# The second vector of the first modulation: from VectorE to TensorE, with a sixth row buffer

### Which function is being tuned?

```python
c_act = jax.nn.silu(c)                                  # c: (1, 1024)
for layer in range(DEPTH):
    mod = c_act @ ada_w[layer] + ada_b[layer]           # ada_w[layer]: (1024, 6 * 1024)
    sh1, sc1, g1, sh2, sc2, g2 = [m[:, None, :] for m in jnp.split(mod, 6, axis=-1)]
    hmix = rmsnorm(x, norm_mix[layer]) * (1.0 + sc1) + sh1
    ...
    y = hgrn2_mixer(hmix, hg_w_in[j], ...)              # begins with hmix @ w_in
    x = x + g1 * y
    ...
```

### Which lines change?

The first vector stays as it was. The second is multiplied on TensorE: each landed row block is the stationary side, its column of `silu(c)` the moving side, in eight products of one column each, and the eight blocks add up in one PSUM bank. The products stand between the square sums of the norm (blocks 8 to 12) and behind them (13 to 15). The accumulator of the second vector in SBUF becomes a sixth row buffer, so six blocks are asked for at once, and the small vectors' loads are issued behind the sixth. Blocks 14 and 15 wait for TensorE's use of blocks 8 and 9 instead of VectorE's. The fillers are 2, 2 and 6 instead of 12 and 5.

```diff
--- before.py
+++ after.py
@@ -21,7 +21,7 @@
 NEG = -1e30
 RAW = 4
 SPL = 2
-FIRST = 5
+FIRST = 6
 UP_GROUPS = KF // 2
 
 LN_EXP = 6
@@ -180,7 +180,7 @@
         self.ps = nc.alloc_psum_tensor("ps", [P, 8, S], F32)
         self.eps, self.lb, self.oml = self.small[:, 0:1], self.small[:, 8:16], self.small[:, 16:24]
         self.mod_rows = sb("mod_rows", [P, 1024], at=self.h_at)
-        self.first = [self.m_raw[0][:, :], self.m_raw[1][:, :]] + [self.m_acc[:, k, :] for k in (2, 3, 4)]
+        self.first = [self.m_raw[0][:, :], self.m_raw[1][:, :]] + [self.m_acc[:, k, :] for k in (2, 3, 4, 1)]
         self.ident, self.ones = (self.const[:, o:o + w] for o, w in (self.const_at[n] for n in ("ident", "ones")))
 
         self.xin = sb("xin", [P, TT, D], at=ar)
@@ -581,7 +581,7 @@
                 if tile:
                     nc.sync.dma_start(K.rows[first:first + n, tile, :], src).then_inc(*K.rows_landed.more("all"))
         if u >= FIRST:
-            sp.wait_ge(*K["mod_ready"].at(("first", u - FIRST)))
+            sp.wait_ge(*K["mod_ready" if u - FIRST < KD else "mod_summed"].at(("first", u - FIRST)))
         nc.sync.dma_start(K.first[u % FIRST], K.io["ada_w"][0, u % KD * P:(u % KD + 1) * P, u // KD * D:(u // KD + 1) * D]) \
             .then_inc(*K.first_landed[u % FIRST].up(u, 16))
         if u == 2 * KD - 4:
@@ -655,12 +655,28 @@
     for tile in range(1, len(K.vec_rows)):
         turn_rows(tile)
     pe.wait_ge(*K["x_in"].at(KD - 1))
-    tensor_norm_rest(K, "first", 0)
+    pe.wait_ge(*K["small_act"].at("c"))
+    for kt in norm_order("first"):
+        tensor_square_sum(K, "first", kt)
+        if 1 <= kt < 6:
+            tensor_first_mod(K, KD + kt - 1)
+        if kt == 4:
+            pe.wait_ge(*K["mod_ready"].at(("first", KD - 1)))
+            tensor_mod_columns(K, (0, 0), 0, 4)
     pe.wait_ge(*K["vec_copied"].at(3))
-    for part in range(2):
-        pe.wait_ge(*K["mod_ready"].at(("first", 8 * part + 7)))
-        tensor_mod_columns(K, (0, part), part, 4 + part)
-        tensor_stay_busy(K, 12 if part == 0 else 5, 7)
+    for u in range(KD + 5, 2 * KD):
+        tensor_first_mod(K, u)
+        tensor_stay_busy(K, 2 if u < 2 * KD - 1 else 6, 7)
+
+
+def tensor_first_mod(K, u):
+
+    kt = u - KD
+    K.pe.wait_ge(*K.first_landed[u % FIRST].at(u))
+    for n in range(KD):
+        ins = K.nc.tensor.matmul(K.ps[:, 3, n:n + 1], K.first[u % FIRST][:, n * P:(n + 1) * P], K.cvec[:, kt:kt + 1],
+                                 start=kt == n == 0, stop=kt == KD - 1, skip_group_check=True)
+    ins.then_inc(*K["mod_summed"].up(("first", u) if kt < KD - 1 else (0, 1)))
 
 
 def tensor_mod_columns(K, part, slot, bank):
@@ -2301,9 +2317,9 @@
     nc.vector.tensor_tensor(e0, l0, mx, ALU.subtract)
     nc.vector.tensor_tensor(e1, l1, mx, ALU.subtract).then_inc(*K["small_vec"].up("lb_less"))
     dve.wait_ge(*K["small_act"].at("c"))
-    for u in range(2 * KD):
-        part, kt, slot = u // KD, u % KD, u % FIRST
-        acc, c = K.m_acc[:, part, :], K.cvec[:, kt:kt + 1]
+    for kt in range(KD):
+        u, slot = kt, kt % FIRST
+        acc, c = K.m_acc[:, 0, :], K.cvec[:, kt:kt + 1]
         dve.wait_ge(*K.first_landed[slot].at(u))
         if kt == 0:
             ins = nc.vector.tensor_scalar(acc, K.first[slot], c, None, ALU.mult)
@@ -2311,13 +2327,11 @@
             dve.wait_ge(*K["mod_ready"].at(("first", u - 1)))
             ins = nc.vector.scalar_tensor_tensor(acc, K.first[slot], c, acc, ALU.mult, ALU.add)
         ins.then_inc(*K["mod_ready"].up(("first", u)))
-        if u == KD - 1:
-            for tile in range(1, len(K.vec_rows)):
-                keep_rows(tile)
-        elif u == KD + 4:
-            vector_mod_add(K, 0, 0, 4)
+    for tile in range(1, len(K.vec_rows)):
+        keep_rows(tile)
+    vector_mod_add(K, 0, 0, 4)
     vector_split(K, 0)
-    vector_mod_add(K, 0, 1, 5)
+    vector_mod_add(K, 0, 1, 3)
     vector_scales(K, 0, 1, "norm_mix")
     vector_norm_apply(K, "first", "hg_in", lambda kt: K.mod[:, 0, 1, kt:kt + 1], lambda kt: K.mod[:, 0, 0, kt:kt + 1], "ms01")
     dve.wait_ge(*K["small_act"].at("lb"))
```

### Where does the old version spend its time?

The page is one execution under the profiler, slowest core; times in us unless marked ns, Lnnn a source line. Parts: engine busy times, 40 slices in busy tenths (PEclk is TensorE's granted clock), DMA queues, the critical chain, the costliest instruction groups (busy, mean ns, idle before and its releaser), DMA issues.

```text
span 2322.5 us, 33905 instructions
## 1 busy us (share of the span) xinstructions
PE 2276.6 (98%) x13709; PEld 1982.2 (85%) x13709; DVE 1630.0 (70%) x2087; ACT 1049.5 (45%) x1515; POOL 667.5 (29%) x587
## 2 busy tenths in 40 slices
PE   7999999999999999999999999999999999999999
PEld 5888977999887877777999888999888777899987
DVE  6655757988786446736988756988555984788844
ACT  4322244555333447834555445444344363544442
POOL 0111532333122028822333010333010771133200
PEclk9999999999999999999999999999999999999999
DMA  8665025776574320015775525676233212677422
GB/s 293 189 199 164 1 91 142 187 182 154 180 229 141 100 67 1 1 55 145 176 179 147 163 91 163 164 183 153 84 106 93 82 37 73 183 179 179 113 91 82
DMA packets 224083, 304.44 MB, mean 131 GB/s; under 512 B 14314, under 2 KB 165415, under 8 KB 223927
## 3 DMA queue, kind: packets, MB, share of 16 engines
q1 hardware_dynamic: 172980, 219.79, 29.3%
q0 software_dynamic: 50640, 82.29, 17.3%
q10 hardware_dynamic: 306, 0.19, 0.0%
HBM read 300.13 MB, written 2.10 MB: 130 GB/s over the span
## 4 chain that ended last, share of the span: by engine, by line
PE 82%; DVE 9%; POOL 3%; issue 2%; ACT 2%; DMA 1%; ACTq 0%; DVEq 0%; POOLq 0%
PE ps L728 45%; PE ps L1133 10%; PE ps L1135 10%; PE ps L1134 10%; DVE w_lo L2245 2%; DVE dsa_mask L2969 1%; POOL hg_k L3269 1%; PE ps L1259 1%; POOL nsa_p L3359 1%; PE ps L1275 1%; DVE small L2967 1%; DMA m_raw<-in_ada_w 1%; PE ps L700 1%; ACT w_hi L1587 1%; PE ps L669 1%
## 5 line engine op out<-in xcount | busy, mean ns | idle before, releaser
L2245 DVE TENSOR_TENSOR w_lo<-w_raw,w_hi 128x1024 fp32r<-128x1024 f32 (+1 forms) x466 | 650.1, 1396 | 506.4 <-ACT w_hi L1587 505.2
L1587 ACT ACTIVATE w_hi<-w_raw 128x1024 fp32r<-128x1024 f32 (+1 forms) x472 | 495.8, 1051 | 991.3 <-PE ps L728 647.3
L1133 PE MATMUL ps<-feat_t,w_hi 128*128 128x256 f32 x1152 | 326.5, 283 | 3.1 <-DVE hid L2667 2.2
L1134 PE MATMUL ps<-feat_t,w_hi 128*128 128x256 f32 x1152 | 326.0, 283 | 0.0
L1135 PE MATMUL ps<-feat_t,w_lo 128*128 128x256 f32 x1152 | 326.0, 283 | 0.0
L3193 POOL TENSOR_TENSOR w_raw<-w_raw,w_raw 128x1024 f32<-128x1024 f32 x72 | 178.6, 2480 | 457.2 <-DVE w_lo L2245 457.2
L728 PE MATMUL ps<-h_hi,w_hi 128*128 128x512 f32 (+1 forms) x776 | 306.1, 394 | 3.1 <-DVE w_lo L2245 1.6
L728 PE MATMUL ps<-h_hi,w_lo 128*128 128x512 f32 (+1 forms) x776 | 302.2, 389 | 0.0
L728 PE MATMUL ps<-h_lo,w_hi 128*128 128x512 f32 (+1 forms) x776 | 302.1, 389 | 0.0
L1133 PE MATMUL ps<-h_hi,w_hi 128*128 128x256 f32 x864 | 244.9, 283 | 1.9 <-DVE w_lo L2245 1.9
L728 PE MATMUL ps<-ring_hi,w_hi 128*128 128x512 f32 x616 | 242.3, 393 | 3.3 <-DVE ring_lo L2696 3.3
(11 more groups left out here) (436 smaller groups left out, 4194.7 us busy)
## 6 DMA issues: line engine op xcount, KB each, us to landing
w_raw<-in_ffn_w_up SPq DMA_DIRECT2D x126, 512.0 KB, 6.4
w_raw<-in_ffn_w_down SPq DMA_DIRECT2D x176, 256.0 KB, 3.4
w_raw<-in_ffn_w_up POOLq DMA_DIRECT2D x72, 512.0 KB, 7.5
m_raw<-in_ada_w POOLq DMA_DIRECT2D x61, 512.0 KB, 4.6
w_raw<-in_ffn_w_gate SPq DMA_DIRECT2D x54, 512.0 KB, 5.7
w_raw<-in_hg_w_in SPq DMA_DIRECT2D x64, 256.0 KB, 3.1
w_raw<-in_ffn_w_up SPq DMA_DIRECT2D x48, 256.0 KB, 3.0
w_raw<-in_nsa_w_in SPq DMA_DIRECT2D x40, 256.0 KB, 2.9
```

The source lines that it names most:

```text
L1133: K.nc.tensor.matmul(out, hi[:, w], m_hi, start=opens and kt == f == 0, stop=False, skip_group_check=True)
L1134: K.nc.tensor.matmul(out, hi[:, w], m_lo, start=False, stop=False, skip_group_check=True)
L1587: K.nc.scalar.activation(K.half(K.hi(u), width), K.half(K.raw(u), width), ACT.Copy) \
L2245: K.nc.vector.tensor_tensor(K.half(K.lo(u), width), K.half(K.raw(u), width), hi, ALU.subtract) \
```

### What were the times without the change?

| | before |
|---|---|
| time, median of 3 | 2322.08 us (2321.72 to 2323.26) |
| profiled execution, its own time | 2323.76 us |
| span of that profile | 2322.5 us |
| TensorE busy | 2276.6 us, 98% |
| VectorE busy | 1630.0 us, 70% |
| ScalarE busy | 1049.5 us, 45% |
| GpSimd busy | 667.5 us, 29% |

### Faster or slower?

Change in run time: +1.1%.

| | before | after |
|---|---|---|
| time, median | 2321.90 us (2321.48 to 2323.26) | 2348.22 us (2343.89 to 2352.58) |
| ratio | | 1.0109, 95% interval 1.0097 to 1.0121 |
| span of the profile | 2322.5 us | 2351.3 us |
| first real product (`h_hi`, `w_hi`) in the timeline | 40.13 us | 72.73 us |

The kernel is slower by 26.3 us. The forecast had the direction, not the size (7 us). The four executions of the changed kernel fall in two pairs, 2343.9 and 2352.5 us; the profile is of one of the slower pair, so its times lie some 4 us above the median.

The account below looks back on a forecast made before the run. The prediction took TensorE's line of square sums, column products and fillers to bound the start: first real product near 47.2 instead of 40.3 us, about 7 us later, so 2322 + 7 = 2329 us, range 2325.5 to 2331.5.

Parts of the forecast that it names:

- The length of the line: TensorE's work behind the turned small vectors: eight square sums, nine groups, four fillers, 25.6 us, ending at 44.4 us.
- The step that failed: TensorE's line and six fillers summed at full clock: 1.84 us a group, 25.6 us, then 2.7 us of fillers.
- The price of a group at full clock: Eight column products on TensorE: 1.84 us whatever the right side, paced by 16 weight loads of about 0.117 us.
- the start of the line: Turning of the small vectors on TensorE: 17.5 us before, about 1.3 us later behind a sixth block, so 18.8 us.
- VectorE's last wait for a block: Start of the kernel, bound by row block arrival up to about 33 us: VectorE's last wait put at 7.29 us.
- The other side: Groups reading a fresh block hide weight loads, take 1 us or less; line keeps up, 2320 us; faster given 0.08.
- The passage to the end: From the first real product TensorE is busy without a break, so the delay of about 7 us reaches the end.

### Why the prediction had the direction and missed the size

**The main cause.** The change puts eight groups of one-column products into one line on TensorE, and this line, not the arrival of the row blocks, then sets when the first projection can begin. With those products in it the line also runs at a TensorE clock of 1.2 GHz, which nearly doubles it. Of the 26.3 us, some 10 are the length of the line at full clock and some 16 the low clock. Both parts are shown:

- *The length of the line.* With the column products replaced by the same number of microseconds in wide passes (which leaves the weighting by `silu(c)` out), the clock was full, the line took 25.5 us, the first real product came at 46.8 instead of 40.1 us, and the kernel took 2332.2 us, 9.9 us more than the kernel before beside it (2322.4 us). The prediction counted eight square sums, nine groups of 1.84 us and four fillers, 25.6 us, and the first product at 47.2 us. For full clock that sum came out, in part by luck: the nine groups, eight of them in wide form, took 15.4 us and not 16.6, and the square sums 8.4 us and not 7.2, since the first two of them ran mostly at the low clock.
- *The low clock.* In the changed kernel the same line took 47.65 us. Set against the run with wide passes, the first product is 25.9 us later (72.73 against 46.82 us): 22.1 us in the line, 2.4 us in the fillers behind it (4.97 against 2.58 us), 1.4 us because the small vectors were turned later in that execution. The whole kernel is 16 us slower than the wide-pass one (2348.2 against 2332.2 us by the medians, 20.4 us by the spans of the two profiles); the rest of the 25.9 us came back later.

**The step that failed** is that the prediction added up the whole line, and the six fillers behind it, at full clock: 25.6 us for the line, with 1.84 us for every group. The line took 47.65 us, a group 3.41 us and the fillers 4.97 instead of 2.7 us. The 1.84 us were read from one group between square sums and fillers at 2.4 GHz, and carried over to eight groups that stand between little else. The kernel before held a sign of it: behind its second group, which stood behind a wait of 2.20 us, the clock was no longer full. The prediction saw that the fillers there ran slowly and did not ask what had stood ahead of them. In these two lines of the kernel before the last three columns are the clock, the DMA share and GB/s:

```profile
34.00:36.00 2.00, 1.41 (x13) 1.42 (x13) 1.67 (x2) 0.00 (x0) 0.00 (x0) 1.00 0.65 251
36.00:38.00 2.00, 2.00 (x9) 1.73 (x9) 1.28 (x4) 0.10 (x1) 0.95 (x2) 0.62 0.66 175
```

**Why the clock was low.** The first guess was the idle stretch of 4.32 us ahead of the line, since the small vectors' loads now stand behind a sixth block. It was wrong as the cause of the size. With fillers in that stretch the kernel took 2348.0 us; with the small vectors ahead of the sixth block, 2345.9 us; in both the clock was full when the first group began and at 1.2 GHz within that group or just behind it, and stayed there until the last fillers. With the sixth buffer alone and no column products added, the clock fell too, about 1 us behind an idle stretch of 4.05 us, but it was back in the square sums within 4 us, and the time did not change (2324.7 us, ratio 1.0008, interval 0.9998 to 1.0018). With four fillers behind each of the first five groups, and four instead of two behind two later ones, seven of the nine groups took 1.84 us again. So the low clock goes with one-column products that have few wide passes between them. Whether the single column matters or the sixteen weight loads of a group is open, since the run with wide passes changed both. Open too is why the first four passes of square sums had the clock back in the wide-pass run and not in the changed kernel. The Trainium skill, "TensorE: Matmul & The Clock Gate", Part 1 on the clock gate, says the throttled state is the default and activity releases it. The traces agree on the release (in the last fillers the changed kernel's clock went from 0.50 to 0.86 in the stretch from 72 to 74 us, then to 1.00), not on the default: ahead of the first product, from 0 to 8 us, the profile shows 1.00. They add that a TensorE shown as busy for 10.00 us of 10 can stand at 1.2 GHz all through.

**The price of a group at full clock was nearly right.** The prediction put the 16 weight loads of a group at 0.117 us each, whatever stands on the moving side. That was the 1.84 us of the timeline, where neighbours overlap, divided by 16. In the chain of the run with more fillers a group took 1.68 us at full clock, 0.105 us for each load, and in that of the changed kernel 3.20 us at the low clock, 0.200 us. The Trainium skill, "TensorE: Matmul & The Clock Gate", "LDWEIGHTS (loading the stationary operand)", gives the number of columns divided by 1.2 in nanoseconds; for 128 columns that is an estimate of 107 ns. The full-clock chain agrees with its 0.105 us, the 0.200 us at the low clock does not.

**Two smaller readings.** The prediction put the start of the line 1.3 us later for the sixth block, at 18.8 us; in the four kernels with the sixth block ahead of the small vectors and nothing put in between, they were turned at 18.40, 18.45, 19.12 and 19.80 us, the last in the changed kernel. It also called 7.29 us VectorE's last wait for a block. That is the time of this block's load from issue to landing; VectorE itself stood idle for 0.91 us ahead of it. Nothing in the sum hangs on it.

**The other side did not occur.** It supposed that groups on a fresh block hide their weight loads and take 1 us. They took 1.7 us at best. VectorE, which the change relieved, had needed 1.28 us for a block.

**The passage to the end.** The prediction let the delay pass whole. The changed kernel's first product was 32.6 us late and its span 28.8 us longer: 3.8 us came back near 612 us, where a wait of 2.93 us had brought the clock down in the kernel before and the wait at the same place was now 1.64 us. The traces of the four kernels whose first product was late by 20 us or more have no such dip at this place (waits of 1.43 to 1.64 us); those of the kernel before, the one with the sixth buffer alone and the wide-pass one have it (2.93, 2.76 and 2.56 us); what ties it to the start was not tried. Why the executions of the changed kernel fall at 2344 and at 2352 us is not shown either; only one of them has a trace. In the wide-pass run the delay of 6.7 us at the first product had become 8.0 us at the end of the first projection group (72.90 against 64.86 us), of which 0.9 us was a wait for the low half of a weight; at the end of the profile it was 8.4 us.

### What carries over to other kernels?

A float32 product with one moving column cost TensorE two full weight loads here, 0.105 us each at full clock, so moving a matrix-vector product there pays only where TensorE has room in the stretch that sets the end; here it took 1.7 us a block at full clock and 3.2 us at the low one against 1.28 us on VectorE, in a line that also held about 9 us of other work. Add up the line at both clocks before doing it, and read the clock column beside the busy column: a chain of such products between few wide passes ran at 1.2 GHz for 50 us with TensorE shown as 100% busy. If such products must be there, keep wide passes between them, as the run with more fillers did (2343.3 us, still slower than before). Putting the vector on the stationary side and the matrix on the moving side was tried here only with ones in place of the vector.

### What did the runs show of the hardware?

- One-column products pulled TensorE from 2.4 to 1.2 GHz without any idle time beyond 0.57 us ahead of them (fillers up to 18.9 us, clock 1.00 to 24 us, 0.50 from 26 us). A single such group between square sums and fillers did not (27.70 to 29.54 us in the kernel with the sixth buffer alone, clock 1.00 in every stretch from 24 to 42 us).
- In the changed kernel four passes of square sums at 1.2 GHz (20.46 to 23.95 us) did not have the clock back, nor did the two that followed most groups. The same four passes had it back at about 22 us in the wide-pass run, and with the sixth buffer alone it was back within 4 us, in the sixteen passes of the square sums. Wide fillers in a row had it back at about 72 us in the changed kernel.
- The length of an idle stretch alone did not tell whether the clock fell. At the same point of the program it fell in or within about 1 us behind stretches of 4.05, 4.32, 4.33 and 2.87 us and held behind those of 2.98 and 3.09 us; near 610 us it fell in one of 2.93 us.
